# Grouped silus and convolution gates made beside the output product, in a hybrid decoder block

### Which function is being tuned?

```python
u = rms_norm(h, pre_mix_g)                       # h: 16 meta tokens + 2048 tokens, 1024 wide
p = u @ w_in                                     # glu a|gate, q, k, v, gate of conv | gate of attention
gates = sigmoid(p[..., o4:] + gate_b);  g_conv, g_attn = split(gates, 2)
# convolution branch
y = causal_depthwise_conv31(a * sigmoid(gate)) + dw_b
y = silu(layer_norm(y, ln_g, ln_b))
y_conv = y @ w_conv_out
# stick-breaking attention, 16 heads of 64
z = q k^T / 8;  r = reverse_cumsum(softplus(z));  a = exp(z - r);  y_attn = (a v) @ w_attn_out
mix = (g_conv * y_conv + g_attn * y_attn) @ w_o
h = h + rms_norm(mix, post_mix_g)
h = h + rms_norm((silu(a2) * b2) @ w_ffn_out, post_ffn_g)    # a2, b2 = split(rms_norm(h) @ w_ffn_in)
```

### Which lines change?

Four parts. The eight silus of a granule are issued in one run. The layer-norm stage makes only the 32 attention gate tiles and stores them through three tiles of their own; its evictions on VectorE (ls, lb) are held until 1400 keys of scans have been issued after them. The 32 convolution gate tiles (gc) are made in the output stage, between the output products, into the tile that the product then multiplies. The output stage goes in eight blocks of four products (half of the channels, then the other half) and loads each group of normalized tokens twice; its weights come in slices of 128 channels.

```diff
         s += nxt[half:]
+        if c + 1 == KC:
+            s += [("GL", 8), ("GL", 9)]
         s += pieces_of(("cv", c, 1))
...
-    gates = [("gt", f, g) for f in range(16) for g in range(4)]
+    gates = [("gt", f, g) for f in range(8, 16) for g in range(4)]
     def gate():
+        if not gates:
+            return []
         job = gates.pop(0)
...
-    s = [("GL", 0), ("GL", 1), ("LL", 0), ("LL", 1), ("LL", 2)] + gate() + gate()
+    s = [("LL", 0), ("LL", 1), ("LL", 2)]
+    for _ in range(4):
+        s += gate()
     for b in range(NG + 2):
-        n = max(0, len(gates) - 3 * max(0, NG + 1 - b))
         if 2 <= b:
-            s += [("LS", b - 2, c) for c in range(4)]
-        if b < NG:
-            s += [("LC", b), ("LQ", b)]
-        s += gate() if gates else []
-        if 2 <= b:
-            s += [("LS", b - 2, c) for c in range(4, 8)]
+            s.append(("LS", b - 2))
             if b + 1 < NG:
...
         if b < NG:
-            s += pieces_of(("ls", b))
-        for _ in range(min(len(gates), 2 + (n > 2))):
-            s += gate()
+            s += [("LC", b), ("LQ", b)]
+        s += gate()
         if 1 <= b <= NG:
             s += pieces_of(("lb", b - 1))
-        s += [] if gates else [("GAP",)]
-    while gates:
-        s += gate()
+        if b % 4:
+            s += gate()
+        if b < NG:
+            s += pieces_of(("ls", b))
+        if b == NG - 1:
+            assert not gates
+            s += [("GW", f) for f in range(4)]
+        if b == NG:
+            s += [("CW", 0), ("CW", 1), ("GAP",)]
     return s
...
-    s = [("CL", 0)] + [("RL", n) for n in range(4)] + [("GAP",)] * 6
-    for g in range(4):
-        for f in range(KC):
-            s += pieces_of(("co", g, f))
-        if g < 3:
-            s += [("CL", g + 1)] + [("GAP",)] * 6
+    s = [("CL", 0), ("CW", 2), ("CW", 3)]
+    for n in range(4):
+        s += pieces_of(("gc", n, 0))
+    for blk in range(8):
+        hh, g = blk // 4, blk % 4
+        co = [("co", g, 4 * hh + j) for j in range(4)]
+        h2, g2 = (blk + 1) // 4, (blk + 1) % 4
+        nxt = [pieces_of(("gc", 4 * h2 + j, g2)) for j in range(4)] if blk < 7 else [[]] * 4
+        def output(j):
+            return pieces_of(co[j]) + ([("CW", 4 + j)] if blk == 3 else [])
+        def gate(j):
+            return nxt[j] + ([("GW", 4 + j)] if blk == 2 else [])
+        s += output(0) + output(1) + gate(0) + output(2) + gate(1) + output(3)
+        if blk < 7:
+            s.append(("CL", blk + 1))
+        s += gate(2) + gate(3)
     return s
...
     plan = []
-    pend6, pend5, stores = [], [], []
+    pend6, pend5, stores, work = [], [], [], [0]
...
         waiting = [x[0] for x in stores]
-        if waiting.count("GS") > 1 or (job[0] == "cv" and "YS" in waiting):
+        if waiting.count("GS") > 1 or (job[0] == "cv" and "YS" in waiting) or job[0] == "gc":
             plan.extend(stores)
...
     def flush5():
-        job = pend5.pop(0)
+        job = pend5.pop(0)[0]
         while job[0] == "gla" and ("gg",) + job[1:] in pend6:
+            flush6()
+        while job[0] == "co" and ("gc", job[2], job[1]) in pend6:
             flush6()
...
             plan.append(("TS", job))
-            n = 8 * job[1] + job[2]
-            if 1 <= n <= 28:
-                plan.append(("RL", n + 3))
+    def scanned(u):
+        work[0] += nkeys(u)
+        while pend5 and (pend5[0][0][0] not in ("ls", "lb") or work[0] - pend5[0][1] >= 1400):
+            flush5()
...
         plan.append(el)
-        if el[0] == "LS" and el[2] == KC - 1:
+        if el[0] == "LS":
             stores.append(("LO", el[1]))
         if el[0] == "P" and el[2] == job_pieces(el[1]) - 1:
-            (pend5 if el[1][0] in ("gla", "ls", "lb", "co") else pend6).append(el[1])
+            if el[1][0] in ("gla", "ls", "lb", "co"):
+                pend5.append((el[1], work[0]))
+            else:
+                pend6.append(el[1])
...
             plan.append(("SC", u - 1, 0))
-        while pend5:
-            flush5()
+            scanned(u - 1)
         while pend6:
...
                 plan.append(("SC", u - 1, 1))
-                while pend5:
-                    flush5()
+                scanned(u - 1)
         if u:
             plan += [("MU", u - 1, 0), ("MU", u - 1, 1)]
-        while pend5:
-            flush5()
+            scanned(u - 1)
         if u >= 4 and u % 2 == 0:
...
             yv.append(u // 2 - 2)
+    while pend5:
+        flush5()
     while pend6:
...
     dg = [sb("dg%d" % i, [128, 256], F32, RG + 16384 + 1024 * i) for i in range(2)]
+    sgt = [sb("sgt%d" % i, [128, 512], F32, RG + 18432 + 2048 * i) for i in range(3)]
     yst = [sb("yst%d" % i, [128, KC, 128], BF16, RG + 24576 + 2048 * i) for i in range(2)]
-    wco = sb("wco", [128, KC, D], BF16, RG)
-    ycs = sb("ycs", [128, KC, 512], BF16, RG + 16384)
-    gcL = [sb("gcL%d" % i, [128, 512], F32, RG + 24576 + 2048 * i) for i in range(4)]
+    wco = [sb("wco%d" % i, [128, KC, 128], BF16, RG + (4096, 6144, 0, 2048)[i]) for i in range(4)]
+    ycs = sb("ycs", [128, KC, 512], BF16, RG + 8192)
+    gcw = [sb("gcw%d" % i, [128, KC, 128], BF16, RG + (18432, 20480, 22528, 28672)[i]) for i in range(4)]
+    sgc = [sb("sgc%d" % i, [128, 512], F32, RG + (30720, 16384, 24576, 26624)[i]) for i in range(4)]
...
                     f = it[1]
-                    e.wait_ge(f6_mm, NORM_MM if f < 2 else mm_n[("gt", f - 2, 3)])
+                    e.wait_ge(f6_mm, NORM_MM if f < 10 else mm_n[("gt", f - 2, 3)])
                     e.dma_start(out=gaw[f % 2][:], in_=wslab(w_in[:, 5 * D + 128 * f:5 * D + 128 * f + 128])).then_inc(ld_gw[f % 2], 16)
...
                     if G >= 3:
-                        e.wait_ge(silu_done, 8 * (G - 2))
+                        e.wait_ge(silu_done, G - 2)
                     src = y_d[:, 128 * G:128 * G + 128].rearrange("(c p) n -> p c n", p=128)
                     e.dma_start(out=yg[G % 3][:], in_=src).then_inc(ld_yg[G % 3], 16)
+                elif kind == "GW":
+                    f = it[1]
+                    if f == 0:
+                        for r in range(3):
+                            e.wait_ge(st_sg[r], 16 * sg_stores[r])
+                        e.wait_ge(f6_mm, mm_n[("gt", 15, 3)])
+                    if f >= 4:
+                        e.wait_ge(f6_mm, mm_n[("gc", f - 4, 3)])
+                    e.dma_start(out=gcw[f % 4][:], in_=wslab(w_in[:, 5 * D + 128 * f:5 * D + 128 * f + 128])).then_inc(ld_gcw[f % 4], 16)
+                elif kind == "CW":
+                    f = it[1]
+                    if f < 4:
+                        e.wait_ge(silu_done, NG - 2 if f < 2 else NG)
+                    else:
+                        e.wait_ge(f5_mm, mm_n[("co", 3, f - 4)])
+                    e.dma_start(out=wco[f % 4][:], in_=wslab(w_conv_out[:, 128 * f:128 * f + 128])).then_inc(ld_wco[f % 4], 16)
                 elif kind == "CL":
-                    g = it[1]
-                    if g == 0:
+                    blk = it[1]
+                    g = blk % 4
+                    if blk == 0:
+                        e.wait_ge(silu_done, NG - 1)
+                        e.wait_ge(f5_mm, mm_n[("ls", NG - 1)])
+                    else:
+                        e.wait_ge(f5_mm, mm_n[("co", (blk - 1) % 4, 4 * ((blk - 1) // 4) + 3)])
+                    if blk < 4:
                         for i in range(2):
-                            e.wait_ge(st_ycs[i], 16 * NG // 2)
-                            e.wait_ge(st_sg[i], 16 * sg_stores[i])
-                        for hf in range(2):
-                            e.dma_start(out=wco[:, 4 * hf:4 * hf + 4, :],
-                                        in_=w_conv_out[512 * hf:512 * hf + 512, :].rearrange("(kc p) f -> p kc f", p=128)).then_inc(ld_wco, 16)
-                    else:
-                        e.wait_ge(f5_mm, mm_n[("co", g - 1, KC - 1)])
+                            e.wait_ge(st_ycs[i], 16 * 2 * (g + 1))
                     e.dma_start(out=ycs[:], in_=ycs_d[g]).then_inc(ld_ycs, 16)
-                elif kind == "RL":
-                    n = it[1]
-                    g, f = n // 8, n % 8
-                    if n >= 4:
-                        e.wait_ge(st_t1[n % 4], 16 * (n // 4))
-                    e.dma_start(out=gcL[n % 4][:], in_=gt_d[g, :, f, :]).then_inc(ld_rg[n % 4], 16)
                 elif kind == "XR":
...
                                          in_=bank(bb).rearrange("p (t n) -> p t n", t=4), func=AF.Copy).then_inc(ev6, 1)
-                    elif jk in ("gg", "gt"):
+                    elif jk == "gg":
                         s = sg_slot[job]
...
                             e.wait_ge(*sg_free[job])
-                        n = 512 if jk == "gt" else CG[job[2]][1] - CG[job[2]][0]
-                        if jk == "gg":
-                            e.activation(out=sgl[s][:, :n], in_=bank(bb)[:, :n], func=AF.Sigmoid).then_inc(ev6, 1)
-                        else:
```

(121 more changed lines are left out.)

### Where does the old version spend its time?

The page is one execution under the profiler, slowest core; times in us unless marked ns, Lnnn a source line. Parts: engine busy times, 40 slices in busy tenths (PEclk is TensorE's granted clock), DMA queues, the critical chain, the costliest instruction groups (busy, mean ns, idle before and its releaser), DMA issues.

```text
span 2155.3 us, 29265 instructions; the slowest of 8 cores (2097.8 to 2155.3 us)
## 1 busy us (share of the span) xinstructions
PE 1544.9 (72%) x10334; PEld 717.4 (33%) x10472; DVE 1255.4 (58%) x961; ACT 804.4 (37%) x1173; POOL 223.3 (10%) x341
## 2 busy tenths in 40 slices
PE   3676887888868755665565444545488999998998
PEld 2333343433433422233223111222233444443443
DVE  2896997888978755675665554775342233232212
ACT  4542343433424457766877710210012122122111
POOL 3201001000010111111102110100011110010000
PEclk9677998999989976887778676877799999999999
DMA  6467989787796786579656479988877534244230
GB/s 146 97 99 86 135 140 132 112 119 105 128 131 94 133 138 129 115 118 145 122 114 120 99 168 116 149 215 203 292 202 219 167 147 156 88 157 166 80 136 39
DMA packets 487485, 294.18 MB, mean 136 GB/s; under 512 B 401952, under 2 KB 438944, under 8 KB 479152
## 3 DMA queue, kind: packets, MB, share of 16 engines
q1 hardware_dynamic: 353920, 199.49, 41.4%
q0 software_dynamic: 93744, 59.25, 19.3%
q10 hardware_dynamic: 39680, 33.57, 5.7%
HBM read 200.50 MB, written 63.96 MB: 123 GB/s over the span
## 4 chain that ended last, share of the span: by engine, by line
PE 46%; DMA 16%; issue 12%; DVE 10%; ACT 10%; SPq 5%; ACTq 1%; POOL 1%; DVEq 0%; POOLq 0%
PE pp L1426 13%; PE pp L1489 7%; PE pp L1472 7%; PE pp L1476 6%; SPq L771 4%; DMA aT<-aw 4%; PE pp L1379 3%; DVE om L1142 3%; DMA ycs<-ycs_d 3%; DVE aw L1151 3%; DMA gt_d<-sgl 2%; PE pp L1316 2%; DMA h<-x 2%; PE pp L1448 2%; ACT L1071 2%
## 5 line engine op out<-in xcount | busy, mean ns | idle before, releaser
L1142 DVE TENSOR_TENSOR_SCAN om<-om,ones 128x144 f32<-128x144 f32 (+15 forms) x256 | 617.3, 2443 | 102.6 <-ACT om L978 102.3
L978 ACT ACTIVATE om<-pp 128x832 f32<-128x832 f32 (+12 forms) x352 | 294.2, 840 | 591.9 <-PE pp L1316 346.2
L1151 DVE TENSOR_TENSOR aw<-om 128x144 bf16<-128x144 f32 (+15 forms) x256 | 321.1, 1295 | 16.5 <-DMA aT<-aw 16.4
L1426 PE MATMUL pp<-uT,gaw 128*128 128x512 bf16 x486 | 157.7, 471 | 71.7 <-ACT sgl L1012 47.6
L1265 DVE TENSOR_TENSOR hT<-pp,sl 128x512 bf16<-128x512 f32 x88 | 60.2, 690 | 238.4 <-PE pp L1476 207.6
L1472 PE MATMUL pp<-u2T,wsl 128*128 128x512 bf16 x688 | 174.1, 396 | 32.6 <-DVE hT L1265 28.0
L1426 PE MATMUL pp<-uT,wq 128*128 128x512 bf16 (+1 forms) x550 | 142.9, 403 | 51.1 <-ACT sgl L1012 15.8
L1426 PE MATMUL pp<-uT,wsl 128*128 128x512 bf16 (+1 forms) x618 | 136.9, 361 | 49.5 <-DVE ubf L1182 19.6
L1476 PE MATMUL pp<-u2T,wsl 128*128 128x512 bf16 x690 | 168.3, 384 | 0.7
L1316 PE MATMUL pp<-kp,qp 64*128 64x416 bf16 (+12 forms) x704 | 131.3, 375 | 43.6 <-ACT om L978 43.6
L1426 PE MATMUL pp<-ycs,wco 128*128 128x512 bf16 x247 | 76.0, 450 | 111.0 <-DMA ycs<-ycs_d 70.6
(11 more groups left out here) (102 smaller groups left out, 1615.4 us busy)
## 6 DMA issues: line engine op xcount, KB each, us to landing
wsl<-wffin_bf SPq DMA_DIRECT2D x44, 1024.0 KB, 4.9
gt_d<-sgl ACTq DMA_DIRECT2D x64, 256.0 KB, 3.1
wsl<-wo_bf SPq DMA_DIRECT2D x16, 1024.0 KB, 7.0
wffin_bf<-w_ffn_in POOLq DMA_DIRECT2D x22, 512.0 KB, 13.9
xt<-x SPq DMA_DIRECT2D x16, 512.0 KB, 7.1
y_d<-ys ACTq DMA_DIRECT2D x32, 256.0 KB, 5.1
yg<-y_d POOLq DMA_DIRECT2D x16, 512.0 KB, 5.7
gcL<-gt_d POOLq DMA_DIRECT2D x32, 256.0 KB, 4.9
```

Of the source, the lines that this page charges most:

```text
L978: e.activation(out=om[s][:, :, b + off:b + off + w], in_=ppv(n % 2)[:, :, 0:w], func=AF.Sigmoid, scale=-0.125).then_inc(om_done, 1)
L1142: e.tensor_tensor_scan(out=keys, data0=keys, data1=ones1[:, 0:1].to_broadcast([128, n]), initial=1.0, op0=ALU.mult, op1=ALU.mult).then_inc ...
L1151: e.tensor_tensor(out=aw[u % 3][:, h, b:E], in0=om[u % 3][:, h, b + 1:E + 1], in1=om[u % 3][:, h, b:E], op=ALU.subtract).then_inc(mu_done, 1)
L1426: ins = e.matmul(bank(bb)[:, :n], w[:, kc, ws], src[:, kc, us], start=kc == 0, stop=kc == KC - 1)
```

### How fast was the old version?

| | before |
|---|---|
| time, median of 3 | 2144.12 us (2136.66 to 2190.68) |
| the profiled execution's own time | 2156.81 us |
| its span on the slowest core | 2155.3 us (cores 2097.8 to 2155.3) |
| TensorE, VectorE, ScalarE, GpSimd busy | 72%, 58%, 37%, 10% |

### What did the forecast say?

The prediction took no engine as full, the order of waits setting the layer-norm stage's pace. From 2144 us it took 60 (layer-norm stage) and 30 (output stage), added 15 (store waits): 2069 us, range 2020 to 2130 us.

### Did it help?

The edit saved 8.0% of the run time.

| | before | after |
|---|---|---|
| time, median | 2140.39 us of 4 | 1968.67 us of 4 |
| ratio, 95% interval | | 0.9197 (0.9158 to 0.9237) |
| the profiled execution's own time | 2156.81 us | 1966.57 us |
| its span | 2155.3 us | 1964.8 us |

The account below looks back on a forecast made before the run.

Parts of the forecast that it names:

- Both large terms: Layer-norm stage: 60 us off for table loads and VectorE's waits together; output stage: some 30 us off.
- The table loads: ScalarE, layer-norm stage: 32 silu/sigmoid table loads in place of some 104, so about 92 us leave ScalarE.
- the two effects: Layer-norm stage: table time and VectorE's waits for broadcast product and sums overlap, so 60 us credited together.
- The hold of 1400 keys: Layer-norm stage: evictions held until 1400 keys of scans are issued, covering most of VectorE's 61.2 and 30.6 us waits.
- The output stage: Waits for token loads up 10 us, 42.1 us of weight waits gone: some 30 us off, 15 us back for stores.
- 80 us of waits for the eight loads of normalized tokens: Output stage, TensorE: eight loads, each beside two gates of 7.5 us, wait 80 us instead of 70.6 for four.
- The 32 gates cost no more than where they were: Output stage: the 32 gates moved here from the layer-norm stage add no cost over their old place.
- About 15 us back for ScalarE's waits on the stores: Output stage: ScalarE waits for the product's store before overwriting the same tile with a gate, adding about 15 us.
- The 42 us for which the weights waited for the last gate stores go: Output stage: the weights' 42.1 us wait for the last gate stores disappears.

### Why was the prediction wrong?

The prediction said faster, 2069 us with 2020 to 2130 us as its range. It is 1968.67 us, ratio 0.9197 (0.9158 to 0.9237). The direction was right. Both large terms were about half or less of what they are, and the hold of the evictions, named as what takes VectorE's waits away, was not what did it.

The main cause of the gain: VectorE takes its work in a fixed order and has the most work of any engine from the layer-norm stage to the last output, 424.3 us before and 421.8 us after, and the change takes away the waits between. 168 us of idle time went (median of the eight cores, 250 us to 82 us between the same attention units), and the kernel is 172 us faster. Variants of the kernel divide the 172 us: 62 us come from issuing the silus of a granule together, 53 us from the new order of a round in the layer-norm stage (41 us with that order alone, the rest, with the hold, inside the intervals), and 57 us from the new output stage with the 32 gates in it.

The table loads. The prediction took 72 of 104 loads at 1.28 us away, 92 us of ScalarE: right to the load (32 are left). The Trainium skill ("ScalarE: Activation LUTs", section "What ACT_TABLE_LOAD costs") gives 1283 ns for the load and a further 1380 ns of drain for each switch. The trace agrees with the first and shows nothing of the second. In the kernel before 1.31 us pass from the end of one activation to the start of the next around a load (median of all 840 loads on eight cores, 716 of which have no other wait before them); here a cast ends, the table is loaded and a sigmoid starts (start us, us, instruction):

```profile
895.07 1.04 ACT L1062 ACTIVATE lnb<-yg 128x1024 bf16<-128x1024 f32 x1
896.13 1.28 ACT L978 ACT_TABLE_LOAD   x1
897.42 0.81 ACT L978 ACTIVATE om<-pp 128x768 f32<-128x768 f32 x1
```

On time, the prediction credited 60 us to the loads and VectorE's layer-norm waits together, because they would overlap. This step failed. With the silus together and nothing else the kernel was 62 us faster (0.9711), with the broadcast product ahead of the gates and the hold too it was 115 us faster (0.9465). With the silus alone put back apart, the full change was 51 us slower. So the two effects added up here. The reading behind it, which no run isolates, is that VectorE's scans wait for the sigmoids and its evictions for the products at other moments. The term was 115 us and not 60 us.

The hold of 1400 keys. The prediction said that it would cover the 92 us for which VectorE waited on the layer-norm products. These waits did go: counted between the same attention units they were 106.4 us and are 10.6 us. But the hold was not the reason: in the full change without it they were 13.4 us. Without the hold, with the broadcast product put ahead of the gates and sums, 41 of the 53 us were there (0.9519, against 0.9465 with the hold, intervals overlapping); and in the full change without the hold VectorE's idle time up to the end of the layer-norm stage was 54.8 us against 52.6 us. The order in which TensorE was given the products was the main cause, which the diff shows and the prediction passed over.

The output stage. The prediction gave 30 us for it, less 15 us for stores, so 15 us. Two kernels that differ in this part (the full change, and the one with the silus together, the broadcast ahead and the hold, called the half-way kernel here) are 57 us apart. This term failed too. Of its single steps:
- 80 us of waits for the eight loads of normalized tokens, each hidden only by two gates: TensorE waited 16.3 us. Even with the gates left out it waited 53.2 us, 6.7 us a load and not 17.6 us. But these waits are not where the time was: with three of the four loads left out of the half-way kernel, 32 us of them went and 5 us of time, inside the intervals.
- The 32 gates cost no more than where they were: right. With 28 of them left out of the output stage, the time didn't change (0.9214 and 0.9197), since TensorE's waits for loads rose from 16.3 us to 53.2 us. Left out at the old place, in the half-way kernel, they gave 9 us, inside the intervals, while VectorE's idle time fell by 27 us.
- About 15 us back for ScalarE's waits on the stores, a figure with no row behind it: ScalarE waited 45.8 us, but VectorE, which waited for output products alone in this stage (28.0 us), was not held up by it.
- The 42 us for which the weights waited for the last gate stores go: right, and the place where they stood is the largest single one of this stage (below).

What the 57 us are made of is settled only in part. VectorE's idle time from the first layer-norm work (unit 78) to the last output (unit 122) is 149.5 us in the half-way kernel and 80.6 us in the full change. 29 us of the difference lie in two units: from the scan of unit 110 to that of unit 112 pass 61.8 us, 31.6 us of them idle, in the half-way kernel (59.3 to 64.0 us on its eight cores), and 30.8 us, 2.2 us of them idle, in the full change (30.8 to 31.5 us). There the old output stage starts. Waits of the half-way kernel between these scans (GpSimd issues the loads, wco are the weights, ycs the tokens, gt_d the stored gates):

```profile
POOL wco L929 <- DMA gt_d<-sgl: 26.8, 1, 26.8
...
PE pp L1432 <- DMA ycs<-ycs_d: 16.9, 1, 16.9
DVE gcL L1195 <- PE pp L1432: 16.3, 2, 13.6
...
DVE om L1148 <- ACT om L983: 14.4, 1, 14.4
```

In the full change the stage starts at unit 106, and units 106 and 107 take 26.8 us, no more than the 30.1 us that they take in the half-way kernel, where nothing starts. The early loads in slices are the likely reason, but no run changed them alone.

For the rest, neither the later token loads nor spreading the outputs over units 107 to 122 with all gates still ahead (0.9509, no gain) gives it alone. The spread took VectorE's idle time behind unit 106 from 89.0 us to 53.2 us, but ahead of unit 106 it rose from 60.5 us to 86.0 us, and the convolution ended later. Moving 32 gates to where they are free makes that room: the layer-norm stage ends 5 units earlier at about the same estimated cost per unit, and the outputs spread. That reading fits all the runs, but the two weren't tried together without the rest of the new output stage. The Trainium skill ("Perfetto Trace Analysis", section "Optimization Strategy") says that where the most contended engine changes over time, interleaving the regimes may help; the numbers agree with it as far as TensorE's 32 gates, moved beside the outputs, showed no price there, while the time from unit 106 to 122 fell from 303.5 us to 210.7 us (medians of the eight cores).

### What carries over to other kernels?

Where several engines alternate and none is full, cut both traces at the same unit of work, and follow the idle time of the engine with the most work in that stretch. If its work is unchanged, the sum is bound to come out: it shows where the time went, and only variants of the kernel show why. Do it on all cores: the slowest alone gave 199 us here, the median of the eight 170 us, and the time fell by 172 us. Waits of that engine that end on different producers added up here (62 us and 53 us); an overlap between them is to be read from the trace before it is taken off. And a plan's order (which product goes first in a round) is a change of its own, to be priced beside the edits that look larger.

### What did the runs show of the hardware?

- A switch between the silu and the sigmoid table took 1283 ns and little more: 1.31 us from the end of one activation to the start of the next, where two in a row without a load overlapped by 0.1 us (one started at 907.57 us and took 0.97 us, the next started at 908.44 us). 72 fewer gave 62 us (46 to 77 us), 0.86 us each.
- TensorE's granted clock was higher where it had more work: in the stretch of the outputs the granted clock (the mean of its two levels, 1.2 and 2.4 GHz, over the stretch) was 0.92 with the gates beside the outputs and 0.78 without them, where TensorE waits 53.2 us for loads (0.89 to 0.99 and 0.78 to 0.82 on the eight cores). A gate's product took 471 ns on average in the old layer-norm stage, where the clock was 0.77, and 394 ns beside the outputs. The time was the same with and without the gates (0.9197 and 0.9214), so the higher clock didn't shorten the kernel by itself.
- Waits that were removed turned into others: of 32 us of load waits taken from TensorE by leaving three of four token loads out, 20 us came back as waits for VectorE to free the bank that all outputs share.
